# Layer 0's gate weights: from a cast through DRAM to float32 loads straight into SBUF, in a two-layer encoder trunk on 8 cores

## The chip, the cores and the metric

One Trainium2 chip, all 8 NeuronCores. Each core computes one of the 8 sequences of the batch with the same program and its own copy of the weights; the cores don't exchange data. The metric is the device time of the slowest core in microseconds (us).

## What is computed

Two layers run over 2064 tokens (16 learned meta tokens and 2048 of the sequence), D_MODEL 1024. What matters of one layer:

```python
h = rms_norm(x, norm1_g)
proj = h @ w_in                                   # q | k | v | u (pool-in) | gate_pool | gate_sb
gates = jax.nn.sigmoid(gate_pre + b_gate)
g_pool, g_sb = jnp.split(gates, N_BRANCHES, axis=-1)
a = pool_mixer(u, pool_mix, pool_scale)
s = stick_breaking_attention(q, k, v)             # 8 heads of 64, strictly causal, 128-query blocks
merged = g_pool * (a @ w_branch_pool) + g_sb * (s @ w_branch_sb)
x = x + merged @ w_out
h2 = rms_norm(x, norm2_g)
gt, up = jnp.split(h2 @ w_ffn_in, 2, axis=-1)
x = x + (jax.nn.silu(gt) * up) @ w_ffn_out
```

The weights come in as float32 and every matmul takes bfloat16, so each weight is cast on its way. A DMA that casts is issued by GpSimd (POOL, the software queue); SyncE (SP) issues DMAs that keep the type (the hardware queue).

## The kernel before

Five engines run hand-written streams that are joined by semaphores alone; nothing is reordered after the program is written, so each engine's order is the order of its code.

**Tokens and units.** The tokens are kept as five tiles `TT`: tile 0 has the 16 meta tokens, tiles 1 to 4 have 512 tokens each; layer 0 takes them in the order 1, 2, 3, 0, 4. Attention is cut into units, one for each 128-query block and pair of heads: 68 units in layer 0 (four of 16 queries first), with longer and longer key prefixes. For unit u, PE computes the scores (L481, mask at L488), ACT takes the sigmoid (L838), DVE runs the product scan (L1032), POOL forms the weights by a difference (L1201, two instructions, one per head), SP transposes each by DMA (L1339), and PE multiplies with V (`att_av`, L508), three units behind the scores (`LAG = 3`).

**Fills.** PE's other work is spread between the attention steps by `Plan.laid_out`: k and v projections, then u, band and mix, and over the last part the gate work. A gate item (n, i) is output slice n of 8 and token tile i. It has two halves: `half_a` (L524 gate_pool, L531 branch a) and `half_b` (L545 gate_sb, L554 branch s); for the meta tile both are one `meta_item` (L572). ACT takes each half's sigmoid (L889), DVE multiplies it by the branch (L1039, L1049), and POOL adds the halves (`add_halves`, L1183). The halves lie in a ring of five buffers, so ACT's sigmoid of a later item waits for POOL's add of one two or three items before it.

**Gate slabs.** The gate weights of slice n are one slab of 128 x 3072. An item uses slab k = n, or n + 8 for tiles 3 and 4, so a layer reads 16 slabs, each of the 8 twice. They lie in two slots of the tile `WB` by turns (`GATE_AT`, L53). SP issues the load (L1288), after unit u's transposes, where u is two units before the one in which the last item of slab k - 2 is computed; it then waits until PE has done that item, since this frees the slot. Slab 0 waits for the last u projection (L427) and slab 1 for the last mix.

**Casts.** The slabs come from `wgb_d`, a bfloat16 copy in DRAM. For layer 0 it is made at the front: POOL issues the constants, the four slabs of w_in (L1160), the pool mix weights (L1156), then four `cast_gates` of two slabs each (L1165), then `cast_out` for w_out (L1170), and after these starts on attention. SP issues the parameters and the five x tiles (L1311) at the same time. Layer 1's casts are issued beside layer 0's FFN. The out weights are read from their bfloat16 copy at the end of attention (L1297).

**Start of layer 0.** PE, ACT and DVE norm and project tile by tile: norm sums at L403, squares at L775, q and k projections at L415, v at L427. Attention begins after tile 4 has been normed and its q projected.

Of the kernel before, what the change touches and what calls it, by code (L numbers as in the profile page):

```python
# [50 lines left out]

GATE_N = 3072
GATE_AT = (4096, 0)  # L53


STICK_N, W_N = NT + 1, 2176
# [57 lines left out]
class Plan:  # L114
# [20 lines left out]
    def laid_out(self):  # L135
# [50 lines left out]
        spread(of(*SHARES[3:5]), late)  # L186
        return steps

    def unit_fills(self, u, head):

        slots = []
        for v in (u, u + 1):
            mine = [step[5] for step in self.steps if step[0] == v]
            cut = (len(mine) + 1) // 2
            slots += [mine[:cut], mine[cut:]]
        return [f for step in slots[head + 1] for f in step if f[0] in ('ga', 'gb', 'gm')]


PLANS = [Plan(l) for l in range(DEPTH)]


def build_once(tables, strict):
# [8 lines left out]
    wg_d = dt("w_gates", [DEPTH, 8, 128, GATE_N], F32, kind="ExternalInput").ap()  # L211
# [10 lines left out]
    with contextlib.ExitStack() as st:  # L222
# [7 lines left out]
        WB = sb("WB", 4 * 2048, BF16)  # L230
# [7 lines left out]
        def signal(name):  # L238
            return Signal(st.enter_context(nc.semaphore(name)), tables.setdefault(name, {}), strict)

        mm_done = signal("mm_done")
# [4 lines left out]
        cst_in = signal("cst_in")  # L246
        x_in = [signal("x_in%d" % i) for i in range(5)]
        pmx_in = signal("pmx_in")
        out_in = [signal("out_in%d" % c) for c in range(4)]
        cast_done = [signal("cast_done%d" % c) for c in range(5)]  # L250
        wu_in = [signal("wu_in%d" % u) for u in range(4)]
        gate_in = [signal("gate_in%d" % s) for s in range(2)]
# [116 lines left out]
        def _(e):  # L369
            pe = Engine(e)  # L370
# [143 lines left out]
            def half_a(l, n, i):  # L514

                t0, t1 = TT[i]
                N = t1 - t0
                k = PLANS[l].slab[n, i]
                off = GATE_AT[k % 2]
                pe.wait_ge(gate_in[k % 2], (l, k))  # L520
                bank(5)
                for kc in range(8):
                    o_ = off + kc * 128
                    ins = e.matmul(PS(5, 0, N), lhsT=WB[:, o_:o_ + 128], rhs=H(kc, t0, t1), start=kc == 0, stop=kc == 7)  # L524
                ins.then_inc(*mm_done.event(('gp', l, n, i)))
                freed_by[5] = (act_done, ('gp', l, n, i))
                pe.wait_ge(act_done, ('a', l, i, 3))
                bank(6)
                for c in range(4):
                    o_ = off + 2048 + c * 128  # L530
                    ins = e.matmul(PS(6, 0, N), lhsT=WB[:, o_:o_ + 128], rhs=mixv(A0, c, t0, t1),  # L531
                                   start=c == 0, stop=c == 3)
                ins.then_inc(*mm_done.event(('bp', l, n, i)))
                freed_by[6] = (dve_done, ('bp', l, n, i))
# [24 lines left out]
            def meta_item(l, n):  # L559

                t0, t1 = TT[0]
                k = PLANS[l].slab[n, 0]
                off = GATE_AT[k % 2]
                pe.wait_ge(gate_in[k % 2], (l, k))
                pe.wait_ge(act_done, ('a', l, 0, 3))
                pe.wait_ge(act_done, ('o', l, PLANS[l].unit[0, 3]))
                bank(6)
                for c, first, count in ((0, 0, 8), (16, 1024, 8), (32, 2048, 4), (48, 2560, 4)):
                    for kc in range(count):
                        o_ = off + first + kc * 128  # L570
                        moving = H(kc, t0, t1) if count == 8 else mixv(A0 if c == 32 else Q0, kc, t0, t1)
                        ins = e.matmul(PS(6, c, c + 16), lhsT=WB[:, o_:o_ + 128], rhs=moving,  # L572
                                       start=kc == 0, stop=kc == count - 1)
                ins.then_inc(*mm_done.event(('bs', l, n, 0)))
                freed_by[6] = (dve_done, ('bs', l, n, 0))
# [574 lines left out]
        def _(e):  # L1150
            pool = Engine(e)
# [7 lines left out]
            def load_in_slab(l, col0, place, which, kind):  # L1159
                e.dma_start(out=place.rearrange("p (k n) -> p k n", n=512),  # L1160
                            in_=w_in_d[l, :, col0:col0 + 512].rearrange("(k p) n -> p k n", p=128)
                            ).then_inc(*wu_in[which].event((kind, l), 16))

            def cast_gates(l, n0, n1):
                e.dma_start(out=wgb_d[l, n0:n1].rearrange("n p (a c) -> (n p a) c", c=512),  # L1165
                            in_=wg_d[l, n0:n1].rearrange("n p (a c) -> (n p a) c", c=512)
                            ).then_inc(*cast_done[n0 // 2].event(('gates', l, n0), 16))
# [18 lines left out]
            def attention(l):  # L1186
                pool.wait_ge(dve_done, ('blank', l))

                plan = PLANS[l]
                for u, (kb, hp) in enumerate(plan.units):  # L1190
                    nq = KB[kb][1] - KB[kb][0]
                    n = 128 * kb + 16
                    for hh in range(2):
                        for kind, a, b in PLANS[l].unit_fills(u, hh):
                            if kind in ('gb', 'gm') and b < 4:
                                add_halves(l, a, b)

                        pool.wait_ge(dve_done, ('left', l, u, hh))
                        if u >= 2:
                            pool.wait_ge(w_turned[u % 2][hh], (l, u - 2, hh))  # L1200
                        e.tensor_tensor(out=weights(u, hh, nq)[:, 0:n], in0=stick(u, nq)[:, hh, 0:n],  # L1201
                                        in1=stick(u, nq)[:, hh, 1:n + 1],
                                        op=ALU.subtract).then_inc(*pool_done.event(('w', l, u, hh)))

            def last_merge(l):
                kept = PLANS[l].kept
# [20 lines left out]
            for l in range(DEPTH):  # L1227
                if l > 0:
                    pool.wait_ge(mm_done, ('out', l - 1, 4, 7))
                load_in_slab(l, 0, WB[:, 0:4096], 0, 'q')  # L1230
                if l > 0:
                    pool.wait_ge(mm_done, ('fo', l - 1, 5, 4, 7))
                load_in_slab(l, 512, MIX[:, KW0:KW0 + 4096], 1, 'k')
                load_in_slab(l, 1024, MIX[:, VW0:VW0 + 4096], 3, 'v')
                load_in_slab(l, 1536, WB[:, 4096:8192], 2, 'u')
                load_pmx(l)
                if l == 0:
                    for n in range(0, 8, 2):
                        cast_gates(0, n, n + 2)
                    cast_out(0)  # L1240
                if l > 0:

                    e.dma_start(out=CST[:, 576:576 + NBAND], in_=cst_d[:, 576:NCST]).then_inc(*cst_in.event(('bands', l), 16))
                attention(l)
                pool.wait_ge(mm_done, ('av', l, len(PLANS[l].units) - 1))
                for q in range(3):
                    pool.wait_ge(mg_out[q], (l, PLANS[l].kept[q::3][-1]))
                e.dma_start(out=FB[:, WBS0:WBS0 + 4096].rearrange("p (c n) -> p c n", n=1024),
                            in_=wbs_d[l].rearrange("(c p) n -> p c n", p=128)).then_inc(*wbs_in.event(l, 16))
                last_merge(l)  # L1250
                pool.wait_ge(mm_done, ('bs', l, 7, 4))
                pool.wait_ge(pool_done, ('mg', l, 7, 4))
                load_ffn_slab(l, 1)
                pool.wait_ge(mm_done, ('out', l, 2, 7))
                load_ffn_slab(l, 0)
                for j in range(2, 6):
                    pool.wait_ge(mm_done, ('fo', l, j - 2, 4, 7))
                    load_ffn_slab(l, j)
                    if l + 1 < DEPTH and j < 4:
                        cast_gates(l + 1, 4 * j - 8, 4 * j - 6)  # L1260
                        cast_gates(l + 1, 4 * j - 6, 4 * j - 4)
                    if l + 1 < DEPTH and j == 4:
                        cast_out(l + 1)
# [3 lines left out]
        def _(e):  # L1267
# [40 lines left out]
            for i in ORDER:  # L1308
# [3 lines left out]
                            in_=src.rearrange("(k p) t -> p k t", p=128)).then_inc(*x_in[i].event('x', 16))  # L1312
            for l in range(DEPTH):
# [5 lines left out]

                sp.wait_ge(dve_done, ('h1', l, 4, 7))  # L1320
                units, kept, plan = PLANS[l].units, PLANS[l].kept, PLANS[l]
                slabs = {plan.unit_of['u', 16, None] - 2: [0], plan.unit_of['mix', 4, 3] - 2: [1]}
                for k in range(2, 16):
                    n, i = plan.last_of_slab[k - 2]
                    slabs.setdefault(plan.unit_of['gb', n, i] - 2, []).append(k)
                for u, (kb, hp) in enumerate(units):
                    nq = KB[kb][1] - KB[kb][0]
                    for kind, a, b in PLANS[l].unit_fills(u, 0):
# [13 lines left out]
                        if 1 <= late <= 4:  # L1342
                            load_out_part(l, late - 1)
                    for k in slabs.get(u, []):
                        load_gate_slab(l, k)

                sp.wait_ge(mm_done, ('z', l, len(PLANS[l].steps) - 1))
                for q in range(3):
# [21 lines left out]
            for i in range(1, 5):  # L1370
                t0, t1 = TT[i]
                for kc in range(8):
                    sp.wait_ge(dve_done, ('y', i, kc))
                    e.dma_start(out=y_d[kc * 128:(kc + 1) * 128, t0:t1],
                                in_=Y(i, kc)).then_inc(*y_out[kc % 4].event((i, kc), 16))
# [84 lines left out]
```

## Time and profile before

| | us |
|---|---|
| median of 3 runs | 2209.2 |
| lowest and highest | 2207.87 and 2217.34 |
| the profiled execution | 2221.08 |
| its span on the slowest core (core 5) | 2219.2 |
| spans of the 8 cores | 2189.5 to 2219.2 |

| engine | busy us | share of the span |
|---|---|---|
| PE | 1962.0 | 88% |
| DVE | 1233.5 | 56% |
| ACT | 779.0 | 35% |
| POOL | 643.5 | 29% |

| stretch on core 5, us | what runs |
|---|---|
| 0 to 117 | loads, norms, q, k and v projections of layer 0 |
| 117 to 610 | attention of layer 0, gate items from 319 |
| 610 to 1190 | out projection and FFN of layer 0 |
| 1190 to 1650 | projections and attention of layer 1 |
| 1650 to 2219 | out projection, FFN and final norm |

Times in rows are us from the span's start. The granted clock is TensorE's, as a share of full speed. "DMA share" is the mean busy share of the 16 DMA engines of the core. A DMA's time to landing counts from its issue to its last byte. An entry such as `[4.55 <-DMA X<-xT]` says how long the engine sat idle ahead of the instruction and what ended that.

### The profile page before, as it was taken

What the parts mean: (1) busy time and instruction counts of PE and PEld (TensorE: products, weight loads), DVE (VectorE), ACT (ScalarE), POOL (GpSimd) and SP (SyncE); (2) the same over time, 40 slices, a digit from 0 to 9 for tenths busy, and PEclk for the clock granted to TensorE, in tenths of its full rate; (3) what the DMA queues carried; (4) which work ended last, traced back from release to release, by engine and by line L of the source; (5) the groups of instructions that cost most, each with busy time, mean ns of one, the idle gap of its engine ahead of it and who ended that gap; (6) DMA issues with size and microseconds to landing.
All of it is one profiled execution on the core that took longest, in us unless ns stands there. A gap on an engine that the chain in (4) does not pass through costs nothing.

```text
span 2219.2 us, 34460 instructions; the slowest of 8 cores (2189.5 to 2219.2 us)
## 1 busy us (share of the span) xinstructions
PE 1962.0 (88%) x12360; PEld 893.7 (40%) x12360; DVE 1233.5 (56%) x1241; ACT 779.0 (35%) x1285; POOL 643.5 (29%) x401
## 2 busy tenths in 40 slices
PE   4538988999488999999999898999939999999997
PEld 1214443444233444444444344444424444444443
DVE  2217658898636534334354575998944643443455
ACT  3315665555213111111154567655512311111134
POOL 1016546777620000000000564787742000000000
PEclk9769999999789999999999999999969999999999
DMA  9955447687694426324035365888789032032013
GB/s 202 135 66 94 86 98 148 138 174 167 137 248 66 55 60 114 49 48 76 1 110 110 71 98 107 166 175 163 158 162 252 11 57 45 14 57 47 11 39 114
DMA packets 414099, 229.15 MB, mean 103 GB/s; under 512 B 328560, under 2 KB 381936, under 8 KB 413424
## 3 DMA queue, kind: packets, MB, share of 16 engines
q1 hardware_dynamic: 371616, 163.89, 33.5%
q0 software_dynamic: 42320, 63.07, 18.5%
q8 instruction: 104, 1.70, 0.3%
q14 instruction: 59, 0.48, 0.1%
HBM read 187.15 MB, written 39.88 MB: 102 GB/s over the span
## 4 chain that ended last, share of the span: by engine, by line
PE 77%; DMA 7%; issue 4%; SPq 4%; DVE 3%; ACT 3%; another core or an unknown queue 1%; POOL 0%; DVEq 0%; ACTq 0%; POOLq 0%
PE psb L649 26%; PE psb L679 14%; PE psb L427 5%; PE psb L545 5%; PE psb L524 5%; PE psb L415 4%; PE psb L631 4%; PE psb L508 3%; SPq L1339 3%; PE psb L481 3%; PE psb L531 3%; DMA FB<-FB 2%; DMA X<-metaT 2%; PE psb L554 2%; DMA X<-x_spill 1%
## 5 line engine op out<-in xcount | busy, mean ns | idle before, releaser
L1032 DVE TENSOR_TENSOR_SCAN X<-X,psb 128x656 f32<-128x656 f32 (+16 forms) x264 | 617.3, 2372 | 142.0 <-ACT X L838 133.6
L649 PE MATMUL psb<-H,MIX 128*128 128x512 bf16 x2816 | 617.9, 379 | 0.0
L1201 POOL TENSOR_TENSOR X<-X 128x272 bf16<-128x272 f32 (+16 forms) x198 | 389.7, 1971 | 414.2 <-DVE X L1032 328.4
L649 PEld LDWEIGHTS psb<-H,MIX 128*128 128x128 bf16 x2816 | 274.7, 98 | 330.3
L1080 DVE TENSOR_TENSOR MIX<-FB,psb 128x512 bf16<-128x512 f32 x176 | 120.6, 686 | 427.6 <-PE psb L649 426.6
L907 ACT ACTIVATE FB<-psb 128x512 f32<-128x512 f32 (+2 forms) x182 | 106.2, 585 | 706.4 <-PE psb L649 682.3
L679 PE MATMUL psb<-MIX 128*128 128x512 bf16 (+1 forms) x1584 | 318.7, 357 | 9.7 <-DVE MIX L1080 9.6
L838 ACT ACTIVATE X<-psb 128x800 f32<-128x800 f32 (+10 forms) x356 | 288.7, 834 | 69.7 <-PE psb L481 46.4
L1102 DVE TENSOR_TENSOR X<-X,psb 128x512 f32<-128x512 f32 (+1 forms) x390 | 260.1, 680 | 61.1 <-PE psb L679 59.5
L1218 POOL DMA_DIRECT2D MIX<-w_ffn_in x24 | 21.5, 902 | 674.2 <-PE psb L679 661.3
L679 PEld LDWEIGHTS psb<-MIX 128*128 128x128 bf16 x1584 | 142.7, 98 | 178.1 <-issue 14.0
L508 PE MATMUL psb<-FB,MIX 128*64 128x128 bf16 (+2 forms) x2440 | 114.3, 232 | 100.5 <-DMA FB<-X 53.1
L986 DVE SCALAR_TENSOR_TENSOR H<-X,PRM,FB 128x512 bf16<-128x512 f32 (+1 forms) x152 | 90.4, 665 | 117.3 <-ACT FB L762 108.7
L508 PEld LDWEIGHTS psb<-FB,MIX 128*64 128x64 bf16 (+1 forms) x2440 | 84.5, 114 | 157.6 <-issue 145.3
L1201 POOL TENSOR_TENSOR FB<-X 128x144 bf16<-128x144 f32 (+16 forms) x66 | 130.1, 1971 | 47.6 <-DVE X L1032 36.6
L524 PE MATMUL psb<-H,WB 128*128 128x512 bf16 x512 | 123.8, 385 | 8.8 <-ACT MIX L889 4.9
L631 PE MATMUL psb<-MIX,WB 128*128 128x512 bf16 (+1 forms) x576 | 118.8, 366 | 13.0 <-DMA MIX<-merged 13.0
L545 PE MATMUL psb<-H,WB 128*128 128x512 bf16 x512 | 123.8, 385 | 0.0
L481 PE MATMUL psb<-MIX 64*128 64x400 bf16 (+10 forms) x712 | 112.6, 341 | 7.3 <-ACT X L838 5.6
L749 ACT ACTIVATE FB<-X 128x512 bf16<-128x512 f32 (+1 forms) x144 | 77.3, 577 | 90.9 <-DVE X L1066 50.9
L1066 DVE TENSOR_TENSOR X<-X,psb 128x512 f32<-128x512 f32 (+1 forms) x72 | 41.8, 624 | 107.0 <-DMA X<-x_spill 42.6
L826 ACT CAST MIX<-psb 128x128 bf16<-128x128 f32 (+1 forms) x132 | 34.9, 264 | 159.4 <-PE psb L508 157.5
(117 smaller groups left out, 1484.6 us busy)
## 6 DMA issues: line engine op xcount, KB each, us to landing
WB<-w_gates_bf SPq DMA_DIRECT2D x32, 768.0 KB, 5.2
MIX<-w_ffn_in POOLq DMA_DIRECT2D x20, 1024.0 KB, 13.0
X<-xT SPq DMA_DIRECT2D x8, 2048.0 KB, 27.5
w_gates_bf<-w_gates POOLq DMA_DIRECT2D x8, 1536.0 KB, 65.2
MIX<-w_ffn_out POOLq DMA_DIRECT2D x10, 1024.0 KB, 19.2
x_spill<-X SPq DMA_DIRECT2D x4, 2048.0 KB, 8.8
X<-x_spill SPq DMA_DIRECT2D x4, 2048.0 KB, 27.1
MIX<-merged SPq DMA_DIRECT2D x6, 1024.0 KB, 20.0
```

The source lines that it names most:

```text
L481: ins = e.matmul(PS(2 * r + hh, 0, k1 - k0, 0, nq), lhsT=mixv(Q0, hp, q0, q1, p0, p0 + 64), rhs=mixv(K0, hp, q0 + k0, q0 + k1, p0, p0 + 64 ...
L508: ins = e.matmul(PS(4, 0, nq, 64 * hh, 64 * hh + 64), lhsT=V(kk, h * 64, h * 64 + 64, nk), rhs=wt(u, hh, kb + 1, nq)[0:nk, n, :], start=n ...
L524: ins = e.matmul(PS(5, 0, N), lhsT=WB[:, o_:o_ + 128], rhs=H(kc, t0, t1), start=kc == 0, stop=kc == 7)
L545: ins = e.matmul(PS(5, 0, N), lhsT=WB[:, o_:o_ + 128], rhs=H(kc, t0, t1), start=kc == 0, stop=kc == 7)
L631: ins = e.matmul(PS(b, 0, t1 - t0), lhsT=WB[:, o_:o_ + 128], rhs=MG(kc, i), start=kc == 0, stop=kc == 7)
L649: ins = e.matmul(PS(b[gu], 0, N), lhsT=MIX[:, o_:o_ + 128], rhs=H(kc, t0, t1), start=kc == 0, stop=kc == 7)
L679: ins = e.matmul(PS(b, c, c + N), lhsT=MIX[:, o_:o_ + 128], rhs=MIX[:, ab + fc * 512:ab + fc * 512 + N], start=fc == 0, stop=fc == nfc - 1)
L838: e.activation(out=stick(u, nq)[:, :, 1 + k0:1 + k1], in_=z, func=AF.Sigmoid, scale=-1.0).then_inc(*act_done.event(('keep', l, s)))
L1032: e.tensor_tensor_scan(out=left, data0=left, data1=PS(7, 0, 1, 0, nq).to_broadcast([nq, n]), initial=1.0, op0=ALU.mult, op1=ALU.add).then_ ...
L1080: e.tensor_tensor(out=MIX[:, ab + fc * 512:ab + fc * 512 + N], in0=FW[:, lo:lo + N], in1=PS(home['fi', l, j, i, fc, 1], 0, N), op=ALU.mult ...
L1102: e.tensor_tensor(out=x, in0=x, in1=d, op=ALU.add).then_inc(*dve_done.event(('x2', l, j, i, n)))
L1201: e.tensor_tensor(out=weights(u, hh, nq)[:, 0:n], in0=stick(u, nq)[:, hh, 0:n], in1=stick(u, nq)[:, hh, 1:n + 1], op=ALU.subtract).then_in ...
```

## The change

Layer 0's slabs no longer pass through a bfloat16 copy. The four `cast_gates(0, ...)` at the front go; `cast_out(0)` stays. POOL gets a `load_gate_slab` of its own that reads the float32 slab `wg_d` and casts on the way into the slot. It has the same wait for the slot and the same place, after unit u, as SP's had, now behind POOL's two weight instructions of the unit. SP skips layer 0's slabs and keeps layer 1's. PE waits for `gate_cast` in place of `gate_in` in layer 0. The table of places moves into `Plan.slabs_by_unit`, unchanged.

```diff
+FIRST_READ = (1, 0)
...
+        gate_cast = [signal("gate_cast%d" % s) for s in range(2)]
...
-                pe.wait_ge(gate_in[k % 2], (l, k))
+                pe.wait_ge(gate_cast[k % 2] if (l, k) < FIRST_READ else gate_in[k % 2], (l, k))
...
+            def load_gate_slab(l, k):
+                off = GATE_AT[k % 2]
+                if k == 0:
+                    pool.wait_ge(mm_done, ('u', l, 16))
+                elif k == 1:
+                    pool.wait_ge(mm_done, ('mix', l, 4, 3))
+                else:
+                    n, i = PLANS[l].last_of_slab[k - 2]
+                    pool.wait_ge(mm_done, ('gs' if i == 4 else 'bs', l, n, i))
+                e.dma_start(out=WB[:, off:off + GATE_N], in_=wg_d[l, k % 8]).then_inc(*gate_cast[k % 2].event((l, k), 16))
...
+                    for k in slabs.get(u, []):
+                        if (l, k) < FIRST_READ:
+                            load_gate_slab(l, k)
...
                 if l == 0:
-                    for n in range(0, 8, 2):
-                        cast_gates(0, n, n + 2)
                     cast_out(0)
...
                     for k in slabs.get(u, []):
-                        load_gate_slab(l, k)
+                        if (l, k) >= FIRST_READ:
+                            load_gate_slab(l, k)
```

## Rows read from the trace of the kernel before

**Rows 1.** Cores: span and mean granted clock of two of them.

```profile
core 4: 2189.5 us, clock 0.953
core 5: 2219.2 us, clock 0.948
```

**Rows 2.** The chain that ended last, core 5, 0 to 200 us: start, length, what.

```profile
68.09 15.27 another core or an unknown queue
...
121.55 29.57 DMA FB<-FB
```

**Rows 3.** Busy time by stretch, core 5; the last three are clock, DMA share, GB/s.

```profile
70.00:80.00 10.00, 0.00 (x0) 0.00 (x0) 0.00 (x0) 0.00 (x0) 0.00 (x0) 0.50 1.01 114
120.00:130.00 10.00, 0.00 (x0) 0.00 (x0) 0.00 (x0) 0.00 (x0) 0.00 (x0) 0.50 1.04 112
140.00:150.00 10.00, 4.20 (x16) 1.45 (x16) 0.80 (x2) 1.17 (x3) 0.40 (x2) 0.50 0.07 15
```

**Rows 4.** POOL's front casts: timeline (start, length), then landings of gates and out.

```profile
7.02 2.11 POOL L1165 DMA_DIRECT2D w_gates_bf<-w_gates  x4
9.09 0.54 POOL L1170 DMA_DIRECT2D w_out_bf<-w_out  x1
...
DMA to landing us min/median/max: 93.7/114.1/132.7
...
DMA to landing us min/median/max: 141.9/141.9/141.9
```

**Rows 5.** DMA queues between 70 and 90 us: packets, MB, share of 16 engines.

```profile
q0 software_dynamic: 142, 2.16, 98.3%
q1 hardware_dynamic: 45, 0.09, 2.5%
```

**Rows 6.** SP's timeline of the first transposes, core 5.

```profile
117.70 3.76 SPq L1339 DMA_TRANSPOSE FB<-X  x3
121.55 1.16 SPq L1339 DMA_TRANSPOSE FB<-FB  x1
142.91 10.86 SPq L1339 DMA_TRANSPOSE FB<-X  x3
153.86 1.15 SPq L1339 DMA_TRANSPOSE FB<-FB  x1
155.16 3.76 SPq L1339 DMA_TRANSPOSE FB<-X  x3
```

**Rows 7.** Core 4: ACT's start on tile 4, then SP's transposes.

```profile
67.85 1.15 ACT L775 ACTIVATE FB<-X 128x512 bf16<-128x512 f32 x2 [4.55 <-DMA X<-xT]
...
103.39 3.80 SPq L1339 DMA_TRANSPOSE FB<-X  x3
...
145.65 3.81 SPq L1339 DMA_TRANSPOSE FB<-X  x3
```

**Rows 8.** Waits of PE, 300 to 590 us: total, times, longest.

```profile
PE psb L508 <- DMA FB<-FB: 7.2, 1, 7.2
```

**Rows 9.** Waits of SP's queue over the whole span.

```profile
SPq L89 <- PE psb L554: 53.8, 15, 7.8
```

**Rows 10.** PE's timeline around the first use of slab 0.

```profile
308.53 1.89 PE L427 MATMUL psb<-WB,H 128*128 128x512 bf16 x8
...
319.00 3.57 PE L524 MATMUL psb<-H,WB 128*128 128x512 bf16 x8 [0.24 <-ACT MIX L819]
```

**Rows 11.** PE's timeline: slot freed and next slab used, slabs 2 and 15.

```profile
335.01 1.03 PE L554 MATMUL psb<-MIX,WB 128*128 128x512 bf16 x4
...
353.16 1.04 PE L524 MATMUL psb<-H,WB 128*128 128x512 bf16 x4
...
544.57 1.03 PE L554 MATMUL psb<-MIX,WB 128*128 128x512 bf16 x4
...
559.21 1.90 PE L524 MATMUL psb<-H,WB 128*128 128x512 bf16 x8
```

**Rows 12.** Landings: bf16 slabs (300 to 600), w_ffn_in pair at 1789; then both w_branch_sb.

```profile
DMA to landing us min/median/max: 4.5/5.3/7.1
...
DMA to landing us min/median/max: 8.8/10.9/12.9
...
L1248 POOL DMA_DIRECT2D FB<-w_branch_sb x2: 785/797/809, 612.6 to 1653.0; - x2
...
DMA to landing us min/median/max: 17.8/18.3/18.7
```

**Rows 13.** One item's end: POOL's add, ACT's sigmoid, PE's last branch matmuls.

```profile
406.41 1.27 POOL L1183 TENSOR_TENSOR X<-CST,WB 128x512 bf16<-128x512 f32 x1
...
410.27 0.69 ACT L889 ACTIVATE CST<-psb,PRM 128x512 f32<-128x512 f32 x1 [0.49 <-PE psb L545]
...
410.01 1.03 PE L554 MATMUL psb<-MIX,WB 128*128 128x512 bf16 x4
```

**Rows 14.** DVE, 440 to 560 us, by form: one group of scans, busy and mean ns.

```profile
L1032 DVE TENSOR_TENSOR_SCAN X<-X,psb 128x1936 f32<-128x1936 f32 x8 | 33.4, 4176 | 0.0
```

More of the change, by code:

```diff
@@ L187, in laid_out, with slabs_by_unit @@
         return steps
+    def slabs_by_unit(self):
+        slabs = {self.unit_of['u', 16, None] - 2: [0], self.unit_of['mix', 4, 3] - 2: [1]}
+        for k in range(2, 16):
+            n, i = self.last_of_slab[k - 2]
+            slabs.setdefault(self.unit_of['gb', n, i] - 2, []).append(k)
+        return slabs
     def unit_fills(self, u, head):
@@ L563, in meta_item @@
                 off = GATE_AT[k % 2]
-                pe.wait_ge(gate_in[k % 2], (l, k))
+                pe.wait_ge(gate_cast[k % 2] if (l, k) < FIRST_READ else gate_in[k % 2], (l, k))
                 pe.wait_ge(act_done, ('a', l, 0, 3))
@@ L1189, in attention @@
                 plan = PLANS[l]
+                slabs = plan.slabs_by_unit()
                 for u, (kb, hp) in enumerate(plan.units):
@@ L1321, in _ @@
                 units, kept, plan = PLANS[l].units, PLANS[l].kept, PLANS[l]
[L1322 to L1325, printed above, removed]
+                slabs = plan.slabs_by_unit()
                 for u, (kb, hp) in enumerate(units):
```

## Prediction, made before the changed kernel was run

> **What bounds the kernel now.** PE is busy for 88% of the span, so a change pays only where PE stands still. I went first to the cores [rows 1]: core 5 is the slowest, and the spans differ by 30 us, so a stall must be looked for on more than one core. Then I read the chain of waits from the start. In the first 200 us of core 5 it has two long pieces that are not compute: 15.27 us that end when x tile 4 lands, and 29.57 us in which a transpose of attention weights lands [rows 2]. The busy time by stretch shows what lies under them: from 70 to 80 us and from 120 to 130 us no compute engine does anything, PE is granted 0.50 of its clock (the 1.2 GHz level), and the 16 DMA engines are full [rows 3]. Who fills them: POOL issued four gate casts and the out cast before 10 us; the first gate cast lands at 7.0 + 93.7 = 100.7 us, the last at about 8.6 + 132.7 = 141.2, the out cast at 9.1 + 141.9 = 151.0 [rows 4]. Between 70 and 90 us the software queue takes 98.3% of the engines and moves 2.16 MB, while the hardware queue still has 45 packets, 0.09 MB, to go [rows 5]: the tail of tile 4. The transpose that holds the chain ends at 121.55 + 29.57 = 151.1 us, that is 0.1 us after the out cast. So the front is bound by the backlog of the software queue.
>
> Core 4 shows the same with less of the first part: its ACT waits 4.55 us for tile 4, its first transposes come at 103.39, and the ninth at 145.65 [rows 7].
>
> **The change, part by part.**
>
> **Four casts leave the front.** Their landings lie (141.2 - 100.7) / 3 = 13.5 us apart, so the backlog is shorter by 4 x 13.5 = 54 us, and the out cast should land at about 151 - 54 = 97 us, or earlier. Two stalls depend on it.
>
> The transposes: undisturbed, SP issues one in 3.76 / 3 = 1.25 to 1.3 us [rows 6]. The ninth now goes at 155.16; from a start at 117.70 with eight ahead at 1.3 us it would go at 128.1. That is 27 us saved on core 5; the same sum on core 4 gives 145.65 - (103.39 + 10.4) = 32 us. The transposes would start no earlier than about 103 us, after the out cast's 97, so the stall goes altogether. What is late next is the pace of these short units themselves.
>
> Tile 4: core 5's wait of 15.3 us against core 4's 4.6 us at the same place puts the gain at 10.7 us. The bounds are 0 (the out cast's packets take the place of the gates' in the tail) and 15.3 us. I take 10.7, since nearly all other traffic of the front is done by then. The chain from tile 4's landing to the first score, 83.4 to 115 us, is compute and moves with it.
>
> What a row shows of packets is that the hardware queue's last 45 needed until 83.4 us beside a queue that fills the engines [rows 5]. The Trainium skill, page "DMA: Bandwidth & Descriptors", section "Queues, rings and completion order", says that each DMA engine alternates between its queues packet by packet; the trace agrees. By that rule alone the x tail would alternate with at most the few packets of the out cast. It changes no number above.
>
> Together the front gives 27 + 10.7 = about 38 us on core 5. All later work of layer 0 hangs on semaphores, so it moves forward as a whole.
>
> **Sixteen loads move from SP to POOL and read float32.** The price has four terms.
>
> Issue: a software load of this size costs POOL about 0.8 us [rows 12]. 16 x 0.8 = 13 us lie on POOL, which is 55 to 80% busy there and waits for DVE between units; PE sees nothing of them unless the next term does.
>
> POOL's wait for the slot: SP waited 53.8 us in 15 places over both layers, 7.8 at the longest [rows 9]. POOL takes over layer 0's. Behind it stand the weights of the next unit, whose transposes PE needs three units later: in 300 to 590 us PE waited for a transpose once, at the very end [rows 8], so that slack covers some microseconds. Behind it also stand POOL's adds, and ACT's sigmoid of the freeing item can need an add that is now queued behind the wait. I followed the written order of all fourteen such waits: this holds in two, slabs 6 and 9. For slab 6 the add ran at 406.41 and the sigmoid at 410.27; now POOL stands until 410.01 + 1.03 = 411.04, issues for 0.6 to 0.8, adds for 1.27, and the sigmoid comes at about 413 [rows 13]. That is 2.6 us late, and PE's next gate matmuls need its bank. Twice this is 5 us; the bounds are 0, since ACT and PE have other work to go on with, and about 10, if scores queue up behind ACT.
>
> Landing: a bfloat16 slab landed in 5.3 us. Of the float32 loads that cast, the nearest are 1 MB (bfloat16 side) of w_ffn_in at 8.8 us with nothing beside it, and w_branch_sb at 17.8 to 18.7 us with x and merged beside it [rows 12]. The slab has three quarters of that size and runs beside transposes. I take 10.5 us, nearer to the first, since the bfloat16 slabs in the same stretch were not held up much either; both ends are kept. What it may take: slab 0's slot is freed at 308.53 + 1.89 = 310.4 and its first matmul is at 319.0, 8.6 us later [rows 10]. 0.5 + 10.5 - 8.6 = 2.4 us of stall. For slabs 2 to 15 the time from freed slot to first use runs from 12.9 to 24.1 us; slab 2 has 353.16 - 336.04 = 17.1 and slab 15 has 559.21 - 545.60 = 13.6 [rows 11]. At 11 us all fourteen are covered. Seven of the fourteen are under 15 us, so from there each further microsecond would cost PE about seven.
>
> Contention: each load puts 1.5 MB of reads beside the transposes for longer than before. The slack of [rows 8] covers it; 0 to 3 us.
>
> SP loses its waits, which lets some transposes go earlier: 0, as they were not late.
>
> **Sum.** -27 - 10.7 + 2.4 + 5 = -30 us. The profiled execution took 2221.1 us, so it would read 2191; against the median of 2209.2 us, which is 12 us lower, I forecast **2179 us**.
>
> **The rivals.**
>
> **The stall shrinks but stays.** The out cast alone might still hold the first transposes, or tile 4 gains nothing and straggling DMA engines (a share of 0.07 from 140 to 150 us shows that few of them carried the tail [rows 3]) keep some of the 27. For it: core 5's transposes waited for the very last cast, which stays. Against it: 54 us less backlog is more than the stall. Half the transposes' gain and none of tile 4's: -14 + 7 = -7 to -15 us, about 2196.
>
> **The loads give half back in attention.** Landing at 15 us costs slab 0 another 4.5 us and the nearly shortest gaps 1 to 2 us each, some 13 us together, and transposes that come late cost some more: 2221.1 - 38 + 20, on the median about 2192. One way to it is descriptors written late. The scans beside the loads last 4.2 us [rows 14], and a load whose issue waited for one would land at 10.5 + 4.2 = 14.7 us. The Trainium skill, page "SBUF — State Buffer", section "Who interferes with whom", says that VectorE and GpSimd share a port pair that VectorE locks in its two-port modes, and that this starves the descriptors of GpSimd's DMAs. No row here shows such a lock.
>
> **Slower.** One mechanism: the casting load of a slab lands after PE wants it. At 18.7 us, as w_branch_sb, plus 0.6 for the issue, against gaps of 8.6 (slab 0) and 12.9 to 24.1 (slabs 2 to 15), the excess adds up to about 54 us, with the 5 of the adds 59, against a gain of 38: 21 us slower, about 2230. It decides from about 17.5 us after the slot is free. For it: rows of 18 us exist. Against it: those loads stood beside 2 MB x tiles, which fill the engines; attention does not.
>
> **It doesn't do what it says.** The front stays as long, because the first transposes wait for something other than the casts, and only the cost of 7 us is left: 2209 to 2216. Against it speaks the 0.1 us between the two landings.
>
> **How the numbers follow.** Forecast 0.68; the stall stays in part 0.12; half given back 0.10; slower 0.05; no effect on the front 0.05. Low end: 27 + 15.3 saved, 4 us more since PE's clock need not fall to 0.50 in the stall, and no costs: -46, which is 2163; I take 2160. High end: 27 saved, 12 of costs gives 2194; the partial rivals reach to about 2202. The range of 2160 to 2202 leaves out the last two rivals and some tails. A measurement of this kernel tells about 0.5%, 11 us, from no change. Faster by more than that: 0.68 + 0.10 + most of 0.12, 0.88. Within it: 0.07. Slower: 0.05.
>
> **What would show it.** In the front of the changed kernel the out cast should land before 100 us, the first transposes in 2 to 4 us, and no stretch after the first score should have PE at 0.50 with the DMA engines full. Tile 4 should end core 5's wait some 10 us earlier. In attention the slabs should land 9 to 12 us after issue, PE should wait for slab 0 by 2 to 3 us and for no other, and ACT's sigmoids of the items that free slabs 6 and 9 should show a wait for POOL's adds. The stretch from the first gate item to the last unit should be longer by no more than about 8 us. It is wrong if slabs land later than 13 us, if PE waits for POOL's loads at several slabs, or if the first transposes still take over 10 us.

## The result and the profile after

The changed kernel takes 2188.1 us (median), the kernel before 2213.3 in the runs beside it: ratio 0.9885, 95% interval 0.9849 to 0.9921, so 25 us or 1.15% faster. Measured once more, with 2188 us and 0.989 expected, the ratio was 0.9908 (0.9888 to 0.9928), about 20 us. The profiled execution took 2188.45 us, 32.6 less than that of before.

Cores of the changed kernel (the answer to [rows 1]):

```profile
core 3: 2173.9 us, clock 0.960
core 4: 2183.6 us, clock 0.956
core 5: 2176.3 us, clock 0.956
core 6: 2186.6 us, clock 0.958
```

Core 6 is now the slowest, and no core is as late as core 5 was. The chain of waits of core 6, 0 to 200 us (start, length, what), and then SP's timeline of the first transposes (the answers to [rows 2] and [rows 6]):

```profile
26.31 45.40 DMA X<-xT
...
108.67 2.26 DMA FB<-X
...
124.88 3.16 DMA FB<-X
```

```profile
107.37 3.73 SPq L1358 DMA_TRANSPOSE FB<-X  x3
111.18 1.18 SPq L1358 DMA_TRANSPOSE FB<-FB  x1
112.51 4.13 SPq L1358 DMA_TRANSPOSE FB<-X  x3
116.73 1.18 SPq L1358 DMA_TRANSPOSE FB<-FB  x1
118.06 3.81 SPq L1358 DMA_TRANSPOSE FB<-X  x3
```

The piece of 29.57 us is gone. The first eight transposes go one behind the other and the ninth is at 118.06 us, 10.7 us after the first; on core 5 of before that took 37.5. What is left at the front is the wait for tile 4, which lands at 71.7 us. Why the transposes are free is in the busy time by stretch (columns as in [rows 3]), the queues between 70 and 90 us ([rows 5]) and the landing of the out cast ([rows 4]):

```profile
80.00:90.00 10.00, 10.00 (x101) 5.28 (x100) 8.78 (x10) 3.46 (x12) 0.00 (x0) 0.93 0.06 12
...
120.00:130.00 10.00, 6.79 (x44) 2.89 (x43) 4.08 (x7) 3.78 (x8) 3.63 (x7) 0.67 0.24 48
```

```profile
q0 software_dynamic: 96, 1.09, 39.1%
q1 hardware_dynamic: 18, 0.03, 0.6%
```

```profile
DMA to landing us min/median/max: 79.4/79.4/79.4
```

The out cast lands at 7.0 + 79.4 = 86.4 us, 21 us ahead of the first transpose. From 80 to 90 us the share of the DMA engines is down to 0.06, and from 120 to 130 us, where nothing ran before, all engines work.

On the other side stand POOL's loads. Their instructions and landings up to 600 us on core 6, and POOL's waits between 280 and 570 us (total, times, longest):

```profile
L1182 POOL DMA_DIRECT2D WB<-w_gates x16: 570/570/589, 274.8 to 516.8; - x16
...
DMA to landing us min/median/max: 6.9/8.9/11.1
```

```profile
POOL WB L1182 <- PE psb L563: 20.6, 4, 8.0
POOL X L1222 <- DVE X L1041: 20.2, 12, 4.1
POOL WB L1182 <- PE psb L490: 18.1, 5, 9.3
POOL WB L1182 <- PE psb L497: 12.7, 3, 6.5
POOL FB L1222 <- DVE X L1041: 7.3, 4, 2.5
POOL WB L1182 <- PE psb L473: 2.8, 1, 2.8
```

POOL stands 54 us for slots, and its waits for DVE are 28 us there, where the kernel before had 85 between 300 and 590 us: it would have waited anyway. The waits cost PE in two places, on every core. This is the one at slab 6, first POOL's timeline, then ACT's:

```profile
375.33 0.57 POOL L1182 DMA_DIRECT2D WB<-w_gates  x1 [3.46 <-PE psb L563]
375.92 1.27 POOL L1203 TENSOR_TENSOR X<-CST,WB 128x512 bf16<-128x512 f32 x1
```

```profile
377.33 0.69 ACT L898 ACTIVATE CST<-psb,PRM 128x512 f32<-128x512 f32 x1 [3.81 <-POOL X L1203]
```

It is the pattern foretold from [rows 13]: wait, load, add, and only then the sigmoid, 3.8 us late. PE's waits from 280 to 540 us have what follows:

```profile
PE psb L533 <- ACT X L898: 2.7, 1, 2.7
...
PE psb L533 <- ACT CST L898: 2.1, 1, 2.1
```

Slab 0 is a third place, which core 6 doesn't show. The eight cores' sixteen landings have medians of 7.5 to 9.0 us and reach up to 13.9. Where slab 0 landed 8.7 us or later after its issue (cores 1, 3, 4 and 7), PE stood 2.1 to 2.6 us ahead of the first gate matmul; on the other four it stood 0.2 to 0.6, as on all eight of before. Core 4:

```profile
PE psb L533 <- DMA WB<-w_gates: 2.4, 1, 2.4
```

No later slab made PE wait on any core.

To set the stages of different runs side by side I read four times on every core of each profiled run: the start of the ninth transpose (SP's timeline), of the first gate matmul of layer 0 (PE's), the end of the last attention matmul of layer 0, and the end. The table has medians over the 8 cores, in us; "gate stretch" is from the first gate matmul to the last attention matmul, median of the cores' own differences. The experiments are in it already. Disturbed runs are left out of the ratios, and where too few were left there is none.

| kernel | ratio to before, 95% | ninth transpose | first gate matmul | gate stretch | last unit ends |
|---|---|---|---|---|---|
| before | 1 | 147.0 | 312.7 | 290.6 | 603.2 |
| changed | 0.9885 (0.9849 to 0.9921) | 116.2 | 282.7 | 296.1 | 579.5 |
| changed, again | 0.9908 (0.9888 to 0.9928) | 116.8 | 282.0 | 297.4 | 579.5 |
| three_casts | none | 134.5 | 298.8 | 289.6 | 588.7 |
| one_cast | 0.9891 (0.9864 to 0.9918) | 119.2 | 283.1 | 290.8 | 573.4 |
| front_casts_kept | 1.0031 (1.0016 to 1.0046) | 146.9 | 313.0 | 296.5 | 609.7 |
| small_packets | 1.0012 (0.9993 to 1.0031) | 145.9 | 309.4 | 290.7 | 601.0 |
| late_casts | 1.0158 (1.0132 to 1.0184) | 114.1 | 307.5 | 318.5 | 628.0 |
| out_cast_late | 0.9971 (0.9948 to 0.9993) | 112.3 | 287.5 | 297.5 | 584.0 |
| load_after_adds | 0.9943 (0.9921 to 0.9965) | 119.0 | 283.2 | 294.6 | 576.4 |
| pool_loads_bf16 | 0.9894 (0.9875 to 0.9913) | 117.6 | 282.6 | 297.2 | 578.6 |
| move_6_9 | 0.9900 (0.9877 to 0.9924) | 117.9 | 283.1 | 290.0 | 573.1 |
| slab0_copied | 0.9891 (0.9840 to 0.9942) | 116.9 | 280.1 | 290.2 | 570.4 |

So on the median core the front gives 147.0 - 116.2 = 30.8 us, which is carried to the first gate matmul (30.0), and the gate stretch takes back 5.5 to 6.8. Between kernels that don't differ in a stage, the gate stretch repeats within about 1.5 us and the ninth transpose within 3 (116.2 to 119.0 in four executions with the same front).

### The profile page after: what moved, and what is told of

Read it like the earlier page. It is cut to its first block, busy times and chain, and to the rows that moved or that the text cites. A ratio compares the mean times of both kernels' runs of the same rounds, so it can differ in the third digit from the quotient of the medians.

```text
span 2186.6 us, 34453 instructions; the slowest of 8 cores (2169.8 to 2186.6 us)
## 1 busy us (share of the span) xinstructions
PE 1962.4 (90%) x12360; PEld 893.7 (41%) x12360; DVE 1233.6 (56%) x1241; ACT 778.4 (36%) x1285; POOL 650.0 (30%) x413
## 4 chain that ended last, share of the span: by engine, by line
PE 79%; DMA 6%; issue 4%; DVE 3%; SPq 3%; ACT 3%; POOL 0%; DVEq 0%; ACTq 0%; POOLq 0%
PE psb L658 26%; PE psb L688 14%; PE psb L436 6%; PE psb L533 5%; PE psb L554 5%; PE psb L424 5%; PE psb L640 4%; PE psb L517 4%; DMA X<-xT 3%; PE psb L490 3%; PE psb L540 3%; PE psb L563 2%; SPq L1358 2%; PE psb L402 1%; DMA X<-x_spill 1%
## 5 line engine op out<-in xcount | busy, mean ns | idle before, releaser
L533 PE MATMUL psb<-H,WB 128*128 128x512 bf16 x512 | 127.0, 393 | 13.5 <-ACT MIX L898 4.9
L640 PEld LDWEIGHTS psb<-MIX,WB 128*128 128x128 bf16 x576 | 52.8, 100 | 75.8 <-issue 18.2
```

Of the source, the lines that this page charges most:

```text
L640: ins = e.matmul(PS(b, 0, t1 - t0), lhsT=WB[:, o_:o_ + 128], rhs=MG(kc, i), start=kc == 0, stop=kc == 7)
```

## The experiments

The theory: the front's stall is the backlog of the gate casts, about 14 us for each, and what attention takes back comes from POOL's place in the order, at slabs 6 and 9. The rivals: the x tiles or something else bound the front; the loads' float32 traffic is what costs; SP gains by having less to do.

### The front's part alone: one_cast

```diff
-                    for n in range(0, 8, 2):
+                    for n in range(0, 2, 2):
...
+                pair = k % 8 // 2 if l > 0 else k % 8 // 2 % 1
...
-                e.dma_start(out=WB[:, off:off + GATE_N], in_=wgb_d[l, k % 8])...
+                e.dma_start(out=WB[:, off:off + GATE_N], in_=wgb_d[l, pair * 2 + k % 2])...
```

> The kernel before with one gate cast at the front in place of four; layer 0 reads only slabs 0 and 1 of the bfloat16 copy, in place of all eight, so part of its gate weights is left out. SP's loads stay as they were, so this is the front's part of the change alone, but for one cast. Backlog theory (the stall lasts until the software queue is empty, 13.5 to 14.5 us for each gate cast): the out cast lands near 143.8 - 3 x 14 = 101 us, just before the first transposes at 105, and the whole gain of the front is there: 30 us on the median core, ratio about 0.986. If POOL's float32 loads cost 6 us of attention in the changed kernel, as the stage times suggest, this one has first gate item to last unit in about 290 us against 297. Rival (front bound by something else): no change of the front.

Ratio 0.9891. The out cast lands at 99.8 us on the median core, the ninth transpose goes at 119.2, and the gate stretch is 290.8, that of before. The front gain stands without POOL's loads, and the cost of 6 us is gone with them. The ratio of 0.986 that was expected was not reached: it lies just outside the interval (0.9864 to 0.9918). Of the 6 us that layer 0 ends earlier than in the changed kernel (573.4 against 579.5), the total shows nothing.

### A dose of it: three_casts

```diff
-                    for n in range(0, 8, 2):
+                    for n in range(0, 6, 2):
...
+                pair = k % 8 // 2 if l > 0 else k % 8 // 2 % 3
```

> The kernel before with three gate casts at the front; layer 0's slabs 6 and 7 are left out and 0 and 1 read in their place. A dose of the same cause. Backlog theory: out cast lands near 130 us, the ninth transpose goes near 133 in place of 147, 14 us saved. A rival in which the x tiles' arrival sets the front: no change, since tile 4 lands at 70 us on the median core with four casts and with none.

The ninth transpose goes at 134.5 us, 12.5 less than with four casts. Tile 4's landing stays within 3 us in all (70.2 with four, 71.5 with three, 73.1 with one, 70.7 with none) and doesn't follow the number of casts, so the x tiles don't set this. The ninth transpose at 147.0, 134.5 and 119.2 us follows the out cast, which lands at 143.8, 127.5 and 99.8; in the last of the three it no longer holds anything.

### The loads' part alone: front_casts_kept

```diff
                 if l == 0:
+                    for n in range(0, 8, 2):
+                        cast_gates(0, n, n + 2)
                     cast_out(0)
```

> The other part of the change alone: POOL loads layer 0's slabs as float32, and the four gate casts stay at the front, though nobody reads them. Backlog theory with a cost of the loads: the front as before (ninth transpose near 147 us on the median core), and first gate item to last unit 6 us longer than before, 297 against 290.5; so 6 us slower than before, ratio 1.003. Rival (the casts are harmless and the gain comes from SP having less to do): as fast as the changed kernel.

Ratio 1.0031, slower beyond its interval. SP's timeline on its slowest core, 4:

```profile
106.56 3.72 SPq L1360 DMA_TRANSPOSE FB<-X  x3
110.37 1.18 SPq L1360 DMA_TRANSPOSE FB<-FB  x1
137.74 6.32 SPq L1360 DMA_TRANSPOSE FB<-X  x3
```

The stall is back, and the gate stretch is 296.5. The two parts add up: front -30.8, loads +6. That SP has less to do gains nothing.

### Packets or backlog: small_packets

```diff
+                    for a in range(0, GATE_N, 512):
+                        e.dma_start(out=wgb_d[l, n0:n1, :, a:a + 512].rearrange("n p c -> (n p) c"),
+                                    in_=wg_d[l, n0:n1, :, a:a + 512].rearrange("n p c -> (n p) c"))...
```

> All four front casts stay and move the same bytes, but each is issued as six column stripes of 512 elements, so that a row is 2 KB of float32 and a packet can't grow to the 25 KB that the casts' packets have (2.16 MB in 142 packets, mean 15 KB with the short ones of the tail, between 70 and 90 us). The question is why a transpose stands behind the casts at all, on another queue of the same engines. If engines alternate packet by packet, small packets let the transposes through: first transposes in 5 to 8 us, not 20 to 30, and up to 25 us of the stall goes although the backlog lasts as long. If the engines' bandwidth or a common order is what binds, the transposes still end with the backlog and the time is that of before or worse by the cost of more issues (24 x 0.55 us on POOL, which is idle).

Ratio 1.0012, no difference in the total. The packets did get small. The queue between 70 and 90 us, for the same bytes as in [rows 5]:

```profile
q0 software_dynamic: 2275, 2.16, 104.6%
```

On core 4 the first three transposes land in 8.7 to 9.0 us, in place of 21 and more, but the second unit pair's take 20.5 to 23.0 us (the landings of its SP transposes from 102 to 108 us and from 112 to 119 us):

```profile
DMA to landing us min/median/max: 8.7/9.0/9.0
...
DMA to landing us min/median/max: 20.5/21.4/23.0
```

On this core the ninth goes at 138.1 us, 7.5 us earlier than on core 4 of before. But only cores 2, 4 and 6 show this: there the first transpose lands in 9 us and the ninth goes at 138.1 to 143.5. On the other five the first takes 15.6 to 22.3 us and the ninth goes at 145.8 to 147.7, and the median stays at 145.9, after the out cast's 143.4. So the size of the packets is worth some microseconds on three cores of eight, and the bulk of the stall is the amount of queued work. How the engines share their time between the queues stays open.

### The casts moved into attention: late_casts

```diff
                 if l == 0:
-                    for n in range(0, 8, 2):
-                        cast_gates(0, n, n + 2)
-                    cast_out(0)
...
+                    if l == 0 and u in (22, 28, 34, 40):
+                        cast_gates(0, (u - 22) // 3, (u - 22) // 3 + 2)
+                    if l == 0 and u == 48:
+                        cast_out(0)
```

> The bfloat16 copy and SP's loads stay, but the casts leave the front: POOL issues the gate casts after units 22, 28, 34 and 40 and the out cast after unit 48. Backlog theory: the front gains 30 us, as in the changed kernel, without POOL's waits for slots. If the 6 us that the changed kernel loses in attention come from POOL's waits and the longer landing of slab 0, this version has only transposes held up by casts beside them (their slack is 5 to 12 us from unit 28 on, 3 to 5 at unit 22): 2209 - 30 + 0 to 5, 2179 to 2184, ahead of the changed kernel by 4 to 8. Rival: each cast's large packets hold the transposes for 10 us or more and PE waits for them, 4 x 5 us or more lost, 2200.

Ratio 1.0158, 35 us slower: the rival's mechanism at nearly three times its price. The front gains 33 us, and from there to the last unit 58 us are lost. PE's waits from 200 to 590 us on core 4, and then the chain of waits from 200 to 600:

```profile
PE psb L508 <- DMA FB<-X: 28.8, 3, 22.9
PE psb L508 <- DMA FB<-FB: 20.8, 2, 17.7
```

```profile
209.10 11.42 DMA FB<-X
251.08 31.68 DMA FB<-FB
331.76 32.41 DMA FB<-X
427.76 17.28 DMA FB<-X
```

In five places PE waits for a transpose, 50 us in all, and four transposes on the chain take 11 to 32 us, each beside a cast: they land at 220.5, 282.8, 364.2 and 445.0 us, the casts beside them at 218.6, 282.3, 362.2 and 442.1. A transpose that meets a cast lands 0.5 to 3 us after it. At the front a cast that is done ahead of the first transposes costs them nothing; here each costs about 12 us (58 / 5).

### The out cast moved too: out_cast_late

```diff
                 if l == 0:
-                    cast_out(0)
...
+                    if l == 0 and u == 32:
+                        cast_out(0)
```

> The changed kernel with the out cast moved from the front to after unit 32. Theory: the out cast lands at 85 us, 20 us before the first transposes, so it holds nothing: tile 4 lands at 70 us with or without the gate casts on the median core, so it is bound by its own traffic and that of w_in; 0 to 3 us faster, and the moved cast costs 0 to 2. Rival: the x tail alternates with the out cast's large packets, and without them tile 4 lands 5 to 10 us earlier, which moves all by as much.

Tile 4 lands at 66.8 us in place of 70.7, so the out cast did cost the x tail 4 us. But from the ninth transpose to the first gate matmul it takes 175.2 us in place of 165.9: on core 6 the two transposes beside the cast took 18.1 and 16.9 us to land. Net it loses, 0.9971 against 0.9908 on the same chip. The profile shows only part of this: the last unit ends 4.5 us later than in the changed kernel, and the profiled execution, 2193.8 us, was the fastest of the six that count in the ratio; the others took 2204.0 to 2211.3. The out cast's place at the front, where it is done ahead of the first transpose, is the cheap one.

### POOL's place or the float32 traffic: pool_loads_bf16

```diff
                 if l == 0:
+                    cast_gates(0, 0, 2)
                     cast_out(0)
...
-                e.dma_start(out=WB[:, off:off + GATE_N], in_=wg_d[l, k % 8])...
+                e.dma_start(out=WB[:, off:off + GATE_N], in_=wgb_d[l, k % 2])...
```

> The changed kernel, but POOL's loads move bfloat16 from a copy (one gate cast of two slabs at the front, and all of layer 0's slabs are read from these two, so the other six are left out). Same waits, same places, half the bytes read and no cast: it parts POOL's position from the float32 traffic. If the 6 us of the gate stretch come from POOL's waits and the adds behind them, the stretch is 296 us as in the changed kernel. If they come from the float32 traffic and the longer landing, it is 290 to 291 as with SP's loads.

The loads land in 5 us again, and the gate stretch stays at 297.2. ACT's waits for POOL are the same two as in the changed kernel:

```profile
ACT X L898 <- POOL X L1204: 4.0, 1, 4.0
ACT CST L898 <- POOL X L1204: 3.8, 1, 3.8
```

So the cost in the gate stretch is the place in POOL's order. The float32 traffic does show ahead of it: with slabs that land in 5 us PE stands no longer than 0.2 to 0.5 us ahead of the first gate matmul on any core, where in the changed kernel four cores stood 2.1 to 2.6.

### All loads half a unit later: load_after_adds

```diff
                     for hh in range(2):
+                        if hh == 1:
+                            for k in slabs.get(u - 1, []):
+                                if (l, k) < FIRST_READ:
+                                    load_gate_slab(l, k)
...
-                    for k in slabs.get(u, []):
-                        if (l, k) < FIRST_READ:
-                            load_gate_slab(l, k)
```

> The changed kernel with POOL's loads half a unit later: behind the first weight instruction and the adds of the next unit, ahead of its second. Theory: the adds that ACT's sigmoids of slabs 6's and 9's freeing items need are no longer behind POOL's wait, which gives back the 2 to 4 us at each of the two, and POOL's wait is shorter. Slab 0's load comes later by what POOL has to do, 2 to 3 us at most, as the wait for its slot ends last. Net 2 to 5 us faster than the changed kernel. Rival: the sigmoids' waits were covered by other work and slab loads that start later cost as much: no difference, or PE waits at the short gaps and it is 2 us slower.

Ratio 0.9943, slower than the changed kernel by 0.0035, though the two intervals just overlap. The gate stretch is 294.6 us on the median core, but from 290.9 to 308.6 on single ones. On the slowest, core 0, PE waits for slabs and for a transpose (waits from 280 to 540 us), and the chain of waits from 400 to 500 us holds two transposes:

```profile
PE psb L517 <- DMA FB<-FB: 6.2, 1, 6.2
PE psb L533 <- DMA WB<-w_gates: 4.0, 2, 3.1
```

```profile
420.15 22.34 DMA FB<-FB
...
461.89 16.08 DMA FB<-X
```

The load goes out up to 6 us after the slot is free, and slabs 8, 10 and 15 land just when PE wants them. The two transposes cost as much (PE waits 6.2 and 0.6 us for them, and 3.1 and 3.3 for slabs): they land at 442.5 and 478.0 us, with two slab loads that land at 442.3 and 478.2 after 13.8 and 12.3 us. So a slab load, too, can hold a transpose until about the time at which it lands itself. The waits for the adds are gone on all cores; new waits take their place, most of all on the slowest, which sets the time.

### Only the two: move_6_9

```diff
+LATER = (6, 9)
...
+                        if hh == 1:
+                            for k in slabs.get(u - 1, []):
+                                if (l, k) < FIRST_READ and k in LATER:
+                                    load_gate_slab(l, k)
...
-                        if (l, k) < FIRST_READ:
+                        if (l, k) < FIRST_READ and k not in LATER:
```

> The changed kernel with slabs 6 and 9 alone loaded half a unit later, behind the adds; all others stay. These are the two whose freeing item's sigmoid needs an add that stands behind POOL's wait. In the changed kernel ACT waited once 4.0 us for POOL's add and PE 2.7 and 2.1 us for the late sigmoids. Theory: these waits go, the gate stretch of the median core shrinks from 296.8 by 4 to 5 us, and no slab is late, as slab 9 landed 6.2 and slab 6 13.8 us before its use: 2184 to 2186, ratio to the kernel before about 0.987. Rival (the 6 us come from the longer casting loads beside the transposes): the stretch stays at 296 to 297.

The gate stretch is 290.0 us, and on every core between 288.7 and 291.4: all 6 us are back, and ACT's waits for POOL's adds are gone; what is left is this:

```profile
ACT X L848 <- POOL X L1227: 0.2, 1, 0.2
```

This shows the cause of the cost in the gate stretch. The total, 0.9900 (0.9877 to 0.9924) against 0.9908, neither shows the gain nor excludes it: 6 us are 0.003. In the profiled execution tile 4 landed on core 1 at 83.6 us, on the others between 69 and 75, and core 1 is the slowest at the end, with 2194.3 us against a median of 2173.0. That is this execution alone; the two others that count in the ratio took 2188.9 and 2189.8 us, and what held them isn't shown.

### Slab 0 through the copy: slab0_copied, slab0_again

```diff
+                    e.dma_start(out=wgb_d[0, 0:1].rearrange("n p (a c) -> (n p a) c", c=512),
+                                in_=wg_d[0, 0:1].rearrange("n p (a c) -> (n p a) c", c=512)
+                                ).then_inc(*cast_done[0].event(('gates', 0, 0), 16))
                     cast_out(0)
...
-                        if (l, k) >= FIRST_READ:
+                        if not on_pool(l, k):
                             load_gate_slab(l, k)
```

`on_pool` is true in layer 0 for all slabs but slab 0; these lines are SP's.

> As move_6_9, and slab 0's first reading goes as in the kernel before: a cast of that one slab at the front and a bfloat16 load by SP. Theory: the half cast adds 7 us of backlog to one that ends at 85 us, 20 us before the first transposes, so the front keeps its gain, and slab 0 lands 2 to 3 us earlier, which takes away a stall that is 1 to 2 us: 0 to 2 us faster than move_6_9. Rival: tile 4 lands later by some microseconds behind the additional large packets (70.7 us without casts, 73.1 with one), and it is 1 to 3 us slower.

The last unit ends at 570.4 us, the earliest of all, and PE stands no longer than 0.2 to 0.5 us ahead of the first gate matmul on any core: the wait for slab 0 is gone. The interval of the ratio, 0.984 to 0.994, doesn't part it from the changed kernel, so the same kernel was measured again.

> The kernel of slab0_copied unaltered, for more comparisons: its gate stretch ended at 570 us on the median core, 9 us before the changed kernel's 579.5, and its front was as short, but the interval of its ratio (0.984 to 0.994) doesn't part it from the changed kernel's 0.989. Expected if those 9 us reach the end: 2180 to 2184, ratio 0.985 to 0.987. Rival (the slowest core is made by when tile 4 lands on it, 67 to 84 us by chance, and by later stages, which this edit doesn't touch): 2185 to 2190.

There is no ratio for the repetition; its profiled execution took 2187.4 us, with the last unit's end at 572.1. It is not shown to be faster than the changed kernel, though attention of layer 0 ends 7 to 9 us sooner on the median core, 6 of them by what move_6_9 changed. From there to the end the median core took 1595 to 1606 us in these runs with no edit in that part, so differences of this size can be lost there.

## Why the prediction was right, and where it was not

**The sign was right, and so were the causes of the main gain and of the cost; the size in part by luck.** 2179 us was forecast against 2209, a ratio of 0.986; 0.9885 was measured, with 0.986 inside its interval, and 2188 in the range. In the repetition 0.9908 was measured, with 0.986 outside: 20 to 25 us, where 30 were forecast. The comparison's own kernel before was 4 us slower than the three runs that the forecast started from. The sum is near because its errors cancel. Without tile 4's 10.7 us it is -27 + 2.4 + 5 = -19.6; measured on the median core are -30.8 for the transposes and 5.5 to 6.8 for the gate stretch, which makes -24 to -25.

**Backlog per cast.** 13.5 us from [rows 4]; three casts against four gave 12.5 at the ninth transpose. The out cast was put at 97 us or earlier and landed at 86.4; on the median core it lands at 143.8 before and 84.9 after, 14.7 us for each cast.

**The transposes.** 27 us for core 5 and 32 for core 4, worked out from their own rows [rows 6, 7]; the median core gained 30.8. The sum took core 5's 27, and core 5 with its late tile 4 was the exception. one_cast, three_casts and front_casts_kept show that it hangs on the casts.

**Tile 4 is the step that failed.** The prediction gave core 5's late tile 4 to the gate casts and counted 10.7 us [rows 2, 7]. On the median core tile 4 landed at 70.2 us before and 70.7 after: nothing gained. And move_6_9, with no gate cast, has a core at 83.6, as late as core 5 was. One core's 15 us against another's 5 was a difference between cores, and it was read as the effect of a cause that both cores share. Of the eight cores of that trace six had tile 4 at 67.8 to 74.7 us with the same casts. The lower bound of 0 that was kept is what was measured. The sign that the prediction named, core 5's wait ending some 10 us earlier, did come (70.8 us after 83.4), and it proves nothing, as any core can be the late one: in three_casts it is core 7, at 86.0. What makes one core late stays open. The out cast costs the x tail 4 us (out_cast_late).

**The adds.** Two places and 5 us were forecast from the written order and [rows 13]. Measured: the same two, ACT late by 3.8 and 4.0 us, PE by 2.1 and 2.7, the stretch longer by 5.5 to 6.8. move_6_9 takes all of it away. An issue costs POOL 0.57 us, not 0.8.

**Landing of the float32 slabs.** 10.5 us forecast, 8.9 measured on core 6, 6.9 to 13.9 over all cores. The term of 2.4 us for slab 0 was 0 on four cores and about right on the other four, where PE stood 2.1 to 2.6 us. No other slab was late, as said, though the longest landings passed the 13 us that the prediction named as a sign of being wrong: slab 1 on cores 4 and 7, whose first use was further off. The bound of 18 from w_branch_sb was not reached.

**The rule on the shared port.** The Trainium skill's page "SBUF — State Buffer", section "Who interferes with whom", gave a rival in which POOL's issues stretch behind DVE's scans. All sixteen took 567 to 589 ns on every core, with scans of about 4 us beside them, so it had no effect here; no row shows scans in a two-port mode either.

**Packets.** The Trainium skill, page "DMA: Bandwidth & Descriptors", section "Queues, rings and completion order", says that an engine alternates between queues by packets. small_packets agrees with it in the first unit on three cores (9 us in place of 21 on core 4), and not with what one would conclude for the other five or for the stall as a whole, which stayed; the measurement decides.

**The rivals.** That the stall stays is refuted by the 2.3 us landings; that about 20 us are given back in attention, by the stretch of 296, which is 6 longer; slower would have needed landings of 17.5 us. Of the rival in which tile 4 gains nothing, that half came true.

## What to carry to other kernels

Weights that are first needed late should not be copied at the front if a stage of short, dependent transfers starts there: what counted here is when the queued casts were done, and hardly the size of their packets. When a load is moved to another engine's queue, read which later instructions of that engine stand behind its wait and who needs them; here two of layer 0's 32 adds in attention made up the whole cost of the gate stretch. And a stall seen on one core must be looked up on the others before it is priced.

## What the runs showed that was not expected

A DMA transpose that lands in 2.3 us when alone took 11 to 36 us beside one or more casts from DRAM to DRAM, on another queue. The float32 slab loads, which also cast and read 1.5 MB, did less, as they are shorter: transposes in the gate stretch took 5.1 to 5.7 us on average of a core, against 4.6 to 5.1 before. But the longest of the changed kernel took 10 to 16 us against 7 to 8, where PE didn't wait for them, and core 0 of load_after_adds had two of 16 and 22 us that PE did wait for. Moving one cast of 2 MB from the idle front into attention cost 9 us of stretch.

Tile 4 lands up to 17 us later on one core than on another of the same execution (three_casts, 69.2 to 86.0), and which core is late changes. Since the slowest core sets the time, this can hide the 6 us that move_6_9 wins back on all cores, as it did in its profiled execution.
